# Reordering the convolution ahead of the attention gate in a hybrid decoder layer on eight cores

## The edit

The second shift strip is computed right after the first, each in a bank of its own, and the keys are turned after both. The attention gate and the first eight score products come after the convolution's norm chain instead of before the taps. Spills and stacks are issued by ScalarE (one spill for the first three chunks), and the gate weights by SyncE, once the GLU inputs are done. The second half of the queries is made two rounds later, three more rounds have the plain form, and ScalarE adds the pointwise bias ahead of the sign pass.

```diff
-PLAIN_FROM = 20
+PLAIN_FROM = 17
-Q_ROUND = {12: 0, 13: 1}
+Q_ROUND = {14: 0, 15: 1}
...
-        BANK_COL, BANK_KVT, BANK_OWN, BANK_QI, BANK_KB = 4, 5, 7, 3, 2
+        BANK_COL, BANK_KVT, BANK_OWN, BANK_QI, BANK_KB = 4, 0, 7, 3, 2
+        BANK_SHIFT, BANK_SHR = (7, 6), (4, 5)
...
@@ sync
-            spill(range(2))
-            spill(range(2, EARLY))
-            sp.wait_ge(s_lg, NI)
-            stack(range(EARLY), 2, s_u4[0])
-            spill(range(EARLY, CC))
-            sp.wait_ge(s_wip, 1)
-            stack(range(EARLY, CC), 3, s_u4[1])
+            sp.wait_ge(s_agp, 2 * CC)
+            for k in range(KC):
+                load(gate_w[:, k, :], w_gate[k], s_gw[k // HC])
...
@@ tensor
             shift_row(0)
+            shift_row(1)
             for b in range(TB):
-                pe.wait_ge(s_kvs, b + 1)
+                pe.wait_ge(s_kvs, max(b + 1, 2))
                 last = nc.tensor.transpose(psum[:, BANK_KVT + b // 4, (b % 4) * P:(b % 4 + 1) * P], kvs[:, b, 0:P], ident)
             last.then_inc(s_kvt, 1)
             shift_columns(0)
-            pe.wait_ge(s_srs, 1)
-            shift_row(1)
+            shift_columns(1)
             key_bias(0)
-            shift_columns(1)
+            key_bias(1)
             indexer_queries(0)
-            key_bias(1)
             indexer_queries(1)
...
-            attention_gate()
-            scores(0, NH)
             conv_taps()
...
             conv_rstd()
+            attention_gate()
+            scores(0, NH)
             gate_partials()
             scores(NH, 2 * NH)
             pointwise()
...
@@ scalar
             keep_shift(0)
-            own_inputs(0)
             keep_shift(1)
...
             for p in range(2):
                 nc.scalar.copy(ki_hi[p * HD:(p + 1) * HD, :], two(BANK_KVT)[0:HD, :]).then_inc(s_kih, 1)
+            own_inputs(0)
             own_inputs(1)
...
-                    gate_weights(0)
-
+
+            spill(range(EARLY))
+            act.wait_ge(s_lg, NI)
+            stack(range(EARLY), 1, s_u4[0])
+            spill(range(EARLY, CC))
             act.wait_ge(s_vb, 1)
             nc.scalar.copy(vrow[:], psum[0:1, BANK_ROW, 0:HD]).then_inc(s_kept, 1)
-            gate_weights(1)
...
             nc.scalar.copy(vb[:], psum[:, BANK_VB, 0:HD]).then_inc(s_kept, 1)
-            silu_halves(BANK_GA, gat, s_gap, s_gas)
+            act.wait_ge(s_wip, 1)
+            stack(range(EARLY, CC), 2, s_u4[1])
...
-            for n in range(NH):
-                keep_score(n)
             act.wait_ge(s_dgu, 1)
...
             for c in range(CC):
                 swish(c)
+            silu_halves(BANK_GA, gat, s_gap, s_gas)
+            for n in range(NH):
+                keep_score(n)
...
+            pointwise_bias()
             act.wait_ge(s_theta, 1)
             link(nc.scalar.activation(shp[:], xs[:], ACT.Sign, bias=theta, scale=-1.0, accum_out=signs))
             nc.scalar.activation(signs, signs, ACT.Copy, scale=-TIE).then_inc(s_signs, 1)
-            pointwise_bias()
```

More of the change, by code:

```diff
@@ L457, in shift_row @@
                     pe.wait_ge(shift_landed(half, k), 16)
-                    ins = nc.tensor.matmul(psum[strip:strip + 32, BANK_OWN, :], c_pad[:, k, :], shift_w[:, half, k, :],
+                    ins = nc.tensor.matmul(psum[strip:strip + 32, BANK_SHIFT[half], :], c_pad[:, k, :], shift_w[:, half, k, :],
                                            start=(k < 4), stop=(k >= 4))
@@ L476, in shift_columns @@
                 pe.wait_ge(s_ms, 1)
-                if half == 1:
-                    pe.wait_ge(s_shift, 1)
                 for k in range(HC * half, HC * half + HC):
-                    last = nc.tensor.matmul(psum[:, BANK_COL, SHR + k:SHR + k + 1], srow[:, k * P:(k + 1) * P],
+                    last = nc.tensor.matmul(psum[:, BANK_SHR[half], SHR + k:SHR + k + 1], srow[:, k * P:(k + 1) * P],
                                             ones[:, 0:1], start=True, stop=True)
@@ L567, in _ @@
             pe.wait_ge(s_kil, 2)
+            pe.wait_ge(s_kk, 1)
             for n, i in enumerate(HEADS):
@@ L831, in keep_shift @@
                 act.wait_ge(s_srow, half + 1)
-                nc.scalar.copy(srow[:, halves(half)], psum[:, BANK_OWN, :]).then_inc(s_srs, 1)
+                nc.scalar.copy(srow[:, halves(half)], psum[:, BANK_SHIFT[half], :]).then_inc(s_srs, 1)
             def own_inputs(half):
@@ L863, in _, with spill, stack @@
                 nc.scalar.copy(k_hi[p * HD:(p + 1) * HD, :], kk[HD:P, :]).then_inc(s_khi, 1)
[L864 to L868, removed]
+            def spill(chunks):
+                c, n = chunks[0], len(chunks)
+                act.wait_ge(s_u, chunks[-1] + 1)
+                nc.scalar.dma_start(u_rows[c * P:(c + n) * P, :].rearrange("(c p) t -> p c t", p=P), u[:, c:c + n, :])\
+                    .then_inc(s_spill, 16)
+            def stack(chunks, kept, ready):
+                c, n = chunks[0], len(chunks)
+                act.wait_ge(s_spill, 16 * kept)
+                dst = (u4a if c < EARLY else u4b)[:].rearrange("p c g t -> p (c g) t")
+                for s in range(STACK):
+                    width = min(SPAN, EXT - s)
+                    src = u_rows[c * P:(c + n) * P, s:s + width].rearrange("(g p) t -> p g t", p=GRP)
+                    nc.scalar.dma_start(dst[s * GRP:(s + 1) * GRP, :, 0:width], src).then_inc(ready, 16)
             for c in range(CC):
@@ L1090, in _ @@
                 dve.wait_ge(s_shr, half + 1)
-                V.tensor_tensor(shift8[:, ks], psum[:, BANK_COL, SHR + HC * half:SHR + HC * half + HC],
+                V.tensor_tensor(shift8[:, ks], psum[:, BANK_SHR[half], SHR + HC * half:SHR + HC * half + HC],
                                 col("b_shift", HC * half, HC), ALU.add).then_inc(s_shift, 1)
```

## The computation

```python
h = rmsnorm(x, g_pre) * (1.0 + scale) + shift          # shift, scale, gate = split(silu(c) @ w_ada + b_ada)
q, k, v, g_att, q_i, k_i, w_i, u_glu, g_conv = split(h @ w_in)

iscore = einsum('th,ths->ts', w_i, relu(einsum('thd,sd->ths', q_i, k_i)))   # causal
sel = top_k(iscore, 256)                               # kept keys of each token
s = (q . k[sel]) * HEAD_DIM ** -0.5 - slopes * dist
y_att = (softmax(s) @ v[sel]) * silu(g_att)            # 8 heads, one shared key and value head

a, g = split(u_glu)
u = a * sigmoid(g)
y = causal_depthwise_conv(u, w_dw, width=31) + b_dw
y = silu(layernorm(y, g_n, b_n))
y_conv = (y @ w_pw2 + b_pw2) * silu(g_conv)

out = x + gate * rmsnorm(concat(y_att, y_conv) @ w_out, g_post)
```

## Where the time went without the edit

| | before |
|---|---|
| median of 3 runs | 189.29 us (188.58 to 190.73) |
| the profiled execution: time, span of its slowest core | 185.82 us, 183.8 us |
| PE / DVE / ACT / POOL busy | 157.6 / 127.2 / 72.4 / 46.2 us |
| DVE, idle before the second half of the queries (L1146), waiting for ACT | 1.2 us |
| one search round: in two halves / in the plain form | 1.63 us / 1.77 us |
| PE, idle before the taps (L523), waiting for the stacks | 3.3 us |
| u_rows<-u (spill), issue to landing: two chunks / one chunk (median of two) | 11.3 us / 11.9 us |
| gate_w<-w_gate, issue to landing, median | 7.9 us |

### Its profile

The page is one execution under the profiler, slowest core; times in us unless marked ns, Lnnn a source line. Parts: engine busy times, 40 slices in busy tenths (PEclk is TensorE's granted clock), DMA queues, the critical chain, the costliest instruction groups (busy, mean ns, idle before and its releaser), DMA issues.

```text
span 183.8 us, 3167 instructions; the slowest of 8 cores (180.8 to 183.8 us)
## 1 busy us (share of the span) xinstructions
PE 157.6 (86%) x1214; PEld 128.3 (70%) x1214; DVE 127.2 (69%) x338; ACT 72.4 (39%) x135; POOL 46.2 (25%) x34
## 2 busy tenths in 40 slices
PE   0067999998999999999999984999979798899960
PEld 0066998995549998999996444999648347566630
DVE  1428674675405226999997999999999999858224
ACT  3033354552646017902002090021398547755120
POOL 1950855823010740530002000002454600000001
PEclk9999699999855589999999998799999999999998
DMA  5999999999999999999988992119101930000003
GB/s 111 286 334 321 316 326 351 353 337 289 338 336 342 335 351 332 346 326 286 253 176 207 323 163 60 36 36 378 46 0 47 385 144 0 0 4 0 0 0 114
DMA packets 9681, 38.54 MB, mean 210 GB/s; under 512 B 962, under 2 KB 3650, under 8 KB 7876
## 3 DMA queue, kind: packets, MB, share of 16 engines
q1 hardware_dynamic: 8516, 34.16, 57.9%
q10 hardware_dynamic: 1152, 4.19, 8.6%
HBM read 37.51 MB, written 0.85 MB: 209 GB/s over the span
## 4 chain that ended last, share of the span: by engine, by line
PE 30%; DMA 24%; issue 19%; DVE 9%; SPq 7%; ACT 6%; POOL 3%; DVEq 0%; POOLq 0%; ACTq 0%
DMA scale_w<-w_scale 11%; DMA u_rows<-u 8%; SPq L350 6%; DMA u4a<-u_rows 5%; PE psum L523 5%; PE psum L435 4%; PE psum L600 4%; PE psum L500 4%; DVE xs L1130 3%; PE psum L653 2%; PE psum L458 2%; PE psum L488 2%; PE psum L480 2%; DVE tie L1175 2%; POOL yt L1387 2%
## 5 line engine op out<-in xcount | busy, mean ns | idle before, releaser
L435 PE MATMUL psum<-kvp,xt 128*128 128x192 f32 x128 | 25.8, 363 | 1.5 <-DMA xt<-x_t 1.5
L435 PEld LDWEIGHTS psum<-kvp,xt 128*128 128x128 f32 x128 | 23.9, 215 | 1.6 <-ACT kvp L812 1.6
L538 PEld LDWEIGHTS psum<-h,ag_w 128*128 128x128 f32 x128 | 17.4, 190 | 0.1
L538 PE MATMUL psum<-h,ag_w 128*128 128x158 f32 x128 | 17.4, 297 | 0.0
L1328 POOL TENSOR_TENSOR sqacc<-sqacc,sq 128x1024 f32<-128x1024 f32 x6 | 14.2, 2359 | 11.7 <-ACT sq L816 11.7
L1172 DVE TENSOR_SCALAR_CACHE_REDUCE tie<-lower,small 128x1024 f16<-128x1024 uint16 x12 | 15.3, 1279 | 0.4
L427 PE MATMUL psum<-ones,parts 128*128 128x1 f32 x32 | 4.7, 251 | 11.0 <-DVE parts L1046 11.0
L973 ACT ACTIVATE pr<-pr,small 128x1024 f32<-128x1024 f32 x8 | 9.2, 1150 | 9.8 <-DVE small L1238 9.7
L427 PEld LDWEIGHTS psum<-ones,parts 128*128 128x128 f32 x32 | 4.8, 207 | 11.3 <-issue 9.0
L1175 DVE SCALAR_TENSOR_TENSOR tie<-upper,small,tie 128x512 f16<-128x512 bf16 x15 | 12.2, 811 | 0.5
L812 ACT ACTIVATE kvp<-kv_w,small 128x192 f32<-128x192 f32 x8 | 3.6, 455 | 20.2 <-DVE small L1027 20.2
(11 more groups left out here) (200 smaller groups left out, 338.8 us busy)
## 6 DMA issues: line engine op xcount, KB each, us to landing
scale_w<-w_scale SPq DMA_DIRECT2D x8, 512.0 KB, 14.1
xt<-x_t SPq DMA_DIRECT2D x8, 512.0 KB, 16.6
ag_w<-w_ag SPq DMA_DIRECT2D x4, 1024.0 KB, 24.8
gate_w<-w_gate ACTq DMA_DIRECT2D x8, 512.0 KB, 7.9
wo<-w_out SPq DMA_DIRECT2D x2, 2048.0 KB, 9.2
shift_w<-w_shift SPq DMA_DIRECT2D x3, 1024.0 KB, 22.3
q_w<-w_q SPq DMA_DIRECT2D x1, 2048.0 KB, 30.5
ga_w<-w_ga SPq DMA_DIRECT2D x1, 2048.0 KB, 24.9
```

Source lines behind the costliest of these rows:

```text
L435: last = nc.tensor.matmul(psum[:, b // 2, (b % 2) * KV:(b % 2 + 1) * KV], xt[:, j, b * P:(b + 1) * P], kvp[:, j % 2, :], start=(j == 0 and ...
L538: ins = nc.tensor.matmul(psum[:, AG_BANK[b], 0:EXT], ag_w[:, b, k, :], h[:, k, :], start=(k == 0), stop=(k == KC - 1))
```

## On the chip

New time over old: 1.039, so slower.

The changed kernel takes 195.50 us (median of 4 runs, 195.30 to 195.57); the kernel before took 188.94 us in the same comparison (187.61 to 190.73). The two medians differ by 6.6 us. Executions in which the cores of one die ran clearly longer at a lower granted clock, or that took over 1.5% more than the fastest of the same kernel, are left out of every ratio, and of the times listed with the experiments. The ratio is 1.039, 95% interval 1.034 to 1.044: slower by 3.9%.

What follows compares the result with a forecast made beforehand. TensorE, not VectorE, was to set the end: taps at 100 to 101 plus 46.8 us, against 101.3 needed for 148.1, leaving about 1.3 us of gain; forecast 188.0 us, range 184.0 to 192.5.

Steps and rivals of the forecast that it cites:

- when the taps start: TensorE, ahead of the convolution taps: spill issued near 84.7, 6 us to land, 10 for the stacks, so start at 100 to 101.
- strongest way to the other side: DMA ahead of the taps: gate weights on the other queue, slow spill and stacks, taps at 105, kernel 193 us; no own chance.
- On a queue without backlog: DMA ahead of the taps: the spill, issued near 84.7, finds nothing queued before it and lands in an estimated 6 us.
- The sums around it: TensorE's stretch from tap start: 30.7 + 11.0 - 1.4 = 40.3 us to pointwise end, 46.8 us to selection end.
- break-even: Taps' start on TensorE: must come at 101.3 to match 148.1, and at 97 for the full gain.
- the 1.3 us forecast: End of the search stage: with taps at 100 to 101, about 1.3 us of gain remain.
- The front: Before VectorE's search: second shift strip moved ahead of the transposes into TensorE's waits, about 3.3 us off the path.

## Review

### Why the prediction was wrong

It said 188.0 us with a range of 184.0 to 192.5; the kernel takes 195.5 us, against 188.9 us before. Slower by over 1% had a chance of 0.32.

**The main cause.** TensorE's queue sets the end, and the change put 11 us of products (the gate product and eight scores) behind the taps, where before they ran while the taps waited for their stacked input. The taps themselves did not start earlier: 108.5 to 111.8 us against 108.0 to 112.6. That reordering alone, made in the kernel before, took it from 186.4 to 188.9 us up to 195.1 to 195.6 us, the time of the whole change. The new order could have paid only with stacks (the reads of the taps' input, shifted four ways, in an early group and a late one) that land earlier, and they did not, because the change also issued the 4 MB of gate weights at the same time. Held back until both groups had landed, and nothing else altered, the same kernel took 185.3 us. Held back only until the early group had landed, it took 193.4 to 195.9 us, since the late group then shared the DMA engines with them and the taps stopped before their last quarter for it. Once both groups came first, putting the old order back as well gave 185.6 to 188.1 us, so no gain of either order over the other is shown there.

**The step that failed: when the taps start.** The prediction made everything hang on it, rightly, and put it at 100 to 101 us by an estimate of 6 us for the spill (the write of the taps' input to DRAM) and 10 for the stacks. The spill took 5.6 us. The stacks took 17 to 19 us on the slowest core (the last of the four early ones 13.9 to 18.6 us over the eight cores), because 4 MB of gate weights were in flight beside them. A row for that was at hand: on core 3, the slowest before the change, the stacks took 7.8 to 9.5 us with half of the gate weights issued 5 us ahead of them; on the other cores, where that half had gone out 10 to 13 us ahead, they took 4.6 to 7.7 us. The estimate of 10 us is about that of core 3, carried over to a place where all of the gate weights were in flight. Alone the stacks take 4.9 to 5.7 us. The prediction did name the collision as its strongest way to the other side, with taps at 105 and 193 us; it was 111.8 and 195.5.

"On a queue without backlog" was the thought behind the estimate: the spill and the stacks were to go out on ScalarE's DMA queue with nothing ahead of them, the gate weights on SyncE's. The run that held the gate weights back shows that an empty queue of one's own doesn't shield a transfer: queue and size stayed, and 18.6 us became 5.7. This agrees with the Trainium skill, "DMA: Bandwidth & Descriptors", section "Issuing engines are not separate DMA queues": transfers started from different engines end up on the same 16 DMA engines and interleave there.

**The sums around it held.** From the taps' start to the end of the pointwise product I counted 40.3 us; it ran from 111.81 to 152.08 (148.35 + 3.73): 40.3. Two of its terms were the gate product with the first eight scores, put at 11.0 us and measured at 10.8 (130.09 to 140.93), and 1.4 us taken off, for which the prediction gave no row; what became shorter was the stretch of the other eight scores, 5.1 us before and 3.8 after. From the taps' start to the first row maximum I counted 46.8; it was 157.69 - 111.81 = 45.9, since the steps behind the pointwise product took 5.6 us and not 6.5. With the measured start in place of the estimate, the sum gives 111.8 + 46.8 = 158.6 for the first row maximum, 10.5 us later than the 148.1 of the slowest core before. The profiled spans differ by 9.7 us.

**A smaller error in the break-even.** The prediction compared with 148.1 us, the first row maximum on core 3, and so asked for taps at 101.3. Core 3 was the late one. On the other cores the first row maximum came at 140.4 to 144.3, and the first transposes started at 148.0 to 150.3 without a wait, right behind TensorE's own output products. By the transposes the new order breaks even with taps at 99.4 to 102.2 us: 148.0 to 150.8 before, less the 48.6 us from the taps to the first transposes after the change (111.8 to 160.4 on core 2). So taps at 101, had they come, would have brought about nothing on most cores instead of the 1.3 us forecast; against the 10 us of the main error that is little.

**The front.** I expected VectorE's search to start 3.3 us earlier once the second half of the row of `shift` was computed ahead of the transposes, in time in which TensorE waited. Core 3 did gain 3.4 us (75.9 to 72.5). Six of the other seven lost 2.0 to 5.0 us, for two reasons that their traces show: TensorE waited 1.6 to 2.7 us for the weights of `shift`, with the transposes held back behind it until 50.0 to 50.7, and the 32 query products, now after all column sums and biases, ran wholly or in part at the lower granted clock (0.50, that is 1.2 GHz, on core 2 from 55 to 61 us) and took 5.5 to 6.8 us, where those cores had run them at 1.00 (2.4 GHz) before (2.03 us for sixteen matmuls). So the time that the move was to fill was not all free: part of it was the wait for these weights. It cost nothing in the end: VectorE waits 8.9 to 10.6 us later on for the sign pass.

**What looked like the cause and wasn't.** The largest wait of VectorE, 10.6 us before it may use the signs, invites the reading that the bias ahead of the sign pass is at fault. Swapping the two back left the kernel at 195.8 to 197.5 us: the sign pass also stands behind score evictions that wait for TensorE, and the output products end the stage. The bias ahead of the sign pass did cost something, but under 1 us: from the taps' start to the first transposes the slowest core took 48.2 us without it and 48.6 with it. ScalarE's long issue of the second spill, 7.5 us, is harmless there too, since TensorE waits for the stacks until 111.8. It shows only once the order is put back and nothing else: that kernel took 191.7 to 192.7 us, with the gate product held until 102. How much of that time the held issue is worth was not tested alone.

### What to carry to other kernels

Before moving work out of the time in front of a wait, ask whether that wait becomes shorter: if its end stays, the moved work is added (here 11 us were moved, and the first transposes came 10 us later). Give a small transfer that a whole engine waits for the DMA engines to itself: issue large loads with a late deadline after it has landed, by a wait on its semaphore; moving them to another queue did not protect it here (18.6 us against 5.7). Check the starts of a stage on all cores before taking the slowest core's trace as the rule.

### What the hardware showed that I had not expected

A spill of 79 KB held ScalarE's instruction stream for 7.51 us at its issue (5.0 to 7.5 us over the eight cores), behind four stacks still in flight from the same queue, with the gate weights in flight from the other. With the gate weights held back, the same instruction behind the same four stacks took 0.48 us on every core. Issuing a DMA isn't always cheap for an engine that also computes.

Two queues that were both busy moved equal numbers of packets, not equal numbers of bytes. From 98 to 103 us of the changed kernel's core 2, the view of DMA shows SyncE's queue with the gate weights (q1) and ScalarE's with the stacks (q10) so (packets, MB, share of the time of the 16 engines):

```profile
q1 hardware_dynamic: 356, 1.29, 83.4%
q10 hardware_dynamic: 356, 0.21, 16.5%
```

A packet of the gate weights was 3.6 KB on average and one of the stacks 0.6 KB, so the stacks got a sixth of the engines' time. In the same 5 us, cores 0, 3, 5 and 7 also show the two counts within 3 packets of each other. From 91 to 112 us the gate weights' queue moved 4.06 MB and ScalarE's queue 1.04 MB, over half of the latter after 107, when the gate weights were nearly through; alone, the stacks' 0.94 MB needed about 8 us from the first issue (91.4) to the last landing (99.4).
